# Attention heads taken in pairs: alternating matmuls on TensorE and squares summed on GpSimd

## The chip, the core and the metric

The kernel runs on one core of a Trainium2 chip. A core has TensorE (matrix products, written to eight PSUM banks of 128 x 512 float32), VectorE, ScalarE, GpSimd and the SyncE queue that issues the transfers from HBM. The metric is the time of one execution on the device, in microseconds (us), lower is better. All data are float32. A float32 matmul is stored in the trace as two records of TensorE (and two weight loads); a transpose through TensorE is one record.

## The reference, cut to what matters

One encoder layer over 256 tokens of width 1024. The change touches the first third of it, the two groups of eight heads and the norm of their outputs:

```
proj = rmsnorm(x) @ w_in                    # fq fk fv | f_logit | latents | k_rope
o_fox = attention(fq, fk, fv, causal, + c[t] - c[s])    # 8 heads, 64 wide
o_mla = attention(q_full, k_full, v, block-causal)      # 8 heads, q and k 96 wide, v 64 wide
mixed = concat(rmsnorm(o_fox) * g_fox, rmsnorm(o_mla) * g_mla)
h = x + mixed @ w_o
h = h + cross_attention(rmsnorm(h), rmsnorm(mem))       # keys, values: rmsnorm(mem) @ w_mem_kv
h = h + sum over 32 experts of gate_e * (swiglu(h_n @ w_gate_up[e]) @ w_down[e])
out = rmsnorm(h)
```

The norms of `o_fox` and `o_mla` need, for each token, the sum of squares over the 512 columns of the group. The 32 experts have 12 MB of weights each, 403 MB in all.

## The kernel before, in words

Every engine has one instruction stream, written out by hand in the order in which it is to run; engines wait for each other through semaphores. PSUM is one ring of eight banks: the list `fills()` names every filling of a bank in the order in which TensorE makes them, the n-th goes into bank n mod 8, and `wait_bank`, `wait_filled` and `wait_drained` turn a place in that list into a wait. So the list, the loop of TensorE and the loops of the engines that empty the banks must agree.

The heads run in a loop over i = 0 to 18 (HEADS is 8, there are 16 heads). At step i TensorE makes

- the scores of head i (`scores`, fills "S"). A forgetting head (i below 8) contracts 64 rows of q and k and then 40 rows that hold the decay terms (`augL`, `aug_right`). An even head has its rows at partitions 0 to 63, an odd one at 64 to 127. Each is two products, 128 queries by 128 keys and 128 by 256. A latent head contracts 96 rows in one pass.
- at even i from 2 to 16, one of eight products for the cross-attention's keys and values ("memkv", eight matmuls of 256 columns)
- the three 128 x 128 transposes of the probabilities of head i - 2 ("T")
- the weighted values of head i - 3 (`head_out`, "PV"): two matmuls with 64 weight columns, whose result lies in partitions 0 to 63 of a bank for an even head and in 64 to 127 for an odd one.

VectorE scales and masks the scores (L985), takes maxima, later divides by the sums (L997, L998), and copies memkv results (L1011). ScalarE takes the exponentials (L1312), copies the transposed probabilities to `probT`, which has two places (L1320), and from each head's PV bank writes the output into `oT_v` (L1330) and its square into `sq_v` (L1331), 64 partitions of one of eight chunks of 256 columns. `logit` has three places. GpSimd does nothing here: it sets small tiles at the start and at 228 us (L1217, L1218).

The sums of squares are matmuls with a column of ones (`square_sums`, fill "oss"): 14 of them (seven chunks, two token tiles; L631) ahead of the last head's PV and 2 after it. Then comes the output projection "wo".

SyncE issues the transfers in a fixed order, each behind a wait for the product that last used its place: the first two pieces of expert weights wait for the last memkv, the third for the last PV, others for wo, for the query projection of cross-attention, and so on; nine pieces of 2 MB are on their way before the experts' loop starts. From there a piece is loaded as soon as the experts' matmuls (L766) have read the one before it in its place.

Of the kernel before, what the change touches and what calls it, by code (L numbers as in the profile page):

```python
# [91 lines left out]
MEMKV_AT = tuple(range(2, 2 * HEADS + 1, 2))  # L92
# [8 lines left out]
def fills():  # L101
# [20 lines left out]
    for i in range(2 * HEADS + 3):  # L122
        if i < 2 * HEADS:
            order.append(("S", i))
        if i in MEMKV_AT:
            order.append(("memkv", MEMKV_AT.index(i)))
        if 2 <= i < 2 * HEADS + 2:
            order.append(("T", i - 2))
        if i >= 3:
            order.append(("PV", i - 3))  # L130
        if i == 2 * HEADS + 1:
            order.append(("oss", 0))
# [23 lines left out]
def layer_kernel(nc, A, out):  # L156

    with ExitStack() as ctx:
# [137 lines left out]
        rope_ready = sem("rope_ready")  # L296
        max_ready, exp_ready, prob_ready = sem("max_ready"), sem("exp_ready"), sem("prob_ready")
# [54 lines left out]
        def _(sp):  # L352
# [44 lines left out]
            wait_filled(sp, "memkv", len(MEMKV_AT) - 1)  # L397
            load_gate(0, 0, 0)
            load_gate(1, 0, 0)
            wait_filled(sp, "PV", 2 * HEADS - 1)  # L400
# [55 lines left out]
        def _(pe):  # L456
# [104 lines left out]
            def scores(i):  # L561

                b = wait_bank(pe, "S", i)
                parts = []
                for o, q0, n in ((0, 0, P), (P, P, S)):
                    if i < HEADS:
                        r = slice(64 * (i % 2), 64 * (i % 2) + 64)
                        a = slice(64 * (i % 2), 64 * (i % 2) + 40)
                        ls = [qfT[r, i // 2, q0:q0 + P], augL[a, i // 2, q0:q0 + P]]
                        rs = [kfT[r, i // 2, 0:n], aug_right[a, 0:n]]  # L570
                    else:
                        ls, rs = [qmT[:, i - HEADS, q0:q0 + P]], [kmT[:, i - HEADS, 0:n]]
                    parts += contract(b[:, o:o + n], ls, rs)
                product("S", i, parts)

            def head_out(i):

                wait_drained(pe, "T", i)
                b = wait_bank(pe, "PV", i)
                v = vf_v if i < HEADS else vm_v  # L580
                h, r = i % HEADS, slice(64 * (i % 2), 64 * (i % 2) + 64)
                product("PV", i, [(b[r, 0:S], v[:, 0, h * DH:(h + 1) * DH], probT[:, i % 2, 0:S], True, False),
                                  (b[r, P:S], v[:, 1, h * DH:(h + 1) * DH], probT[:, i % 2, S:S + P], False, True)])

            def square_sums(b, pairs, at):

                return [part for t in range(TT)
                        for part in contract(b[:, at + t:at + t + 1], [sq_v[:, c, t * P:(t + 1) * P] for c in pairs],
                                             [one] * len(pairs))]
# [6 lines left out]
            for i in range(2 * HEADS + 3):  # L596
                if i < 2 * HEADS:
                    if i == HEADS:
# [3 lines left out]
                    scores(i)  # L602
                if i in MEMKV_AT:

                    n = MEMKV_AT.index(i)
# [13 lines left out]
                if 2 <= i < 2 * HEADS + 2:  # L619
                    j = i - 2  # L620
                    pe.wait_ge(prob_ready, j + 1)
                    transposes("T", j, [(P * k, P, logit[:, j % 3, P * k:P * (k + 1)]) for k in range(3)])
                if i >= 3:
                    head_out(i - 3)
                if i == 2 * HEADS + 1:

                    for j in range(2 * HEADS - 2):
                        wait_drained(pe, "PV", j)
                    ss = wait_bank(pe, "oss")
                    for o, l, r, first, stop in square_sums(ss, range(0, 4), 0) + square_sums(ss, range(4, 7), 2):  # L630
                        nc.tensor.matmul(o, l, r, start=first, stop=stop)  # L631
            for i in (2 * HEADS - 2, 2 * HEADS - 1):
                wait_drained(pe, "PV", i)
            product("oss", 0, square_sums(ss, range(7, 8), 4))
# [202 lines left out]
        def _(dve):  # L837
# [165 lines left out]
            for i in range(2 * HEADS + 2):  # L1003
# [4 lines left out]
                if i - 1 in MEMKV_AT:  # L1008
                    n = MEMKV_AT.index(i - 1)
# [4 lines left out]
            link(V.tensor_scalar(o_ssq, b[:, 0:4], 1.0 / 512, EPS, ALU.mult, ALU.add))  # L1014
            V.scalar_tensor_tensor(out=o_ssq[:, 2:4], in0=b[:, 4:6], scalar=1.0 / 512, in1=o_ssq[:, 2:4], op0=ALU.mult,
                                   op1=ALU.add).then_inc(drain_sem("oss"), 1)
# [205 lines left out]
        def _(act):  # L1222
# [83 lines left out]
            for i in range(2 * HEADS + 3):  # L1306
                if i < 2 * HEADS:
# [6 lines left out]
                    last.then_inc(exp_ready, 1)  # L1314
                if 2 <= i < 2 * HEADS + 2:
# [5 lines left out]
                if i >= 3:  # L1321

                    j = i - 3
                    b = wait_filled(act, "PV", j)
                    if j == 0:
# [97 lines left out]
```

## Time and profile before

| | |
|---|---|
| median of 3 runs | 1186.54 us (1182.54 to 1188.91) |
| profiled execution, its own time | 1186.93 us |
| its span, first to last instruction | 1185.1 us |
| TensorE busy | 1126.2 us, 95% |
| VectorE, ScalarE, GpSimd busy | 238.6, 178.6, 1.1 us |
| read from HBM | 430.56 MB |
| chain that ended last | PE 72%, DMA 21%, DVE 5% |
| heads, from the first scores to the output projection | 94.43 to 163.51 us |

The profiled execution is 0.4 us above the median, and its span leaves 1.8 us outside. In the rows below, "PE" is a matmul record and "PEld" a weight load; a busy time of TensorE counts records that overlap once, and a record's duration holds its way through the array, so the pace of a series is read from the starts of two series, not from durations.

### The profile page before, as it was taken

How to read it: one execution, taken by the hardware profiler on the slowest of the kernel's cores; microseconds unless marked ns; L12 is line 12 of the kernel's file. 1: busy time of each engine (PE TensorE's matmuls, PEld its weight loads, DVE VectorE, ACT ScalarE, POOL GpSimd, SP SyncE). 2: the span in 40 equal slices, each digit the busy share in tenths (PEclk: the TensorE clock that was granted, in tenths of full speed). 3: DMA queues.
4: the chain of work that ended last, by engine and by line, in shares of the span. 5: the costliest groups of instructions: out<-in, count | busy, mean ns of one | idle time of the engine just before them, and what ended most of it. 6: DMA issues, size and time to landing. Idle time of an engine off the chain costs nothing.

```text
span 1185.1 us, 13399 instructions
## 1 busy us (share of the span) xinstructions
PE 1126.2 (95%) x5299; PEld 497.8 (42%) x5299; DVE 238.6 (20%) x635; ACT 178.6 (15%) x361; POOL 1.1 (0%) x7
## 2 busy tenths in 40 slices
PE   6999999999999999999999999999899999999986
PEld 3777756653434343433434343434232424242321
DVE  1235522331111111211111111111111111111102
ACT  2315521320101010101010110101010101010101
POOL 0000000000000000000000000000000000000000
PEclk9999999969999999999999999999999999999999
DMA  9344153259999999999999999999999999999995
GB/s 357 130 171 185 72 213 151 80 209 398 429 429 427 429 429 429 427 400 430 428 429 430 426 430 426 430 429 429 429 427 429 429 429 429 428 428 428 427 429 216
DMA packets 38013, 431.86 MB, mean 364 GB/s; under 512 B 4766, under 2 KB 4939, under 8 KB 13419
## 3 DMA queue, kind: packets, MB, share of 16 engines
q1 hardware_dynamic: 37994, 431.62, 86.6%
q8 instruction: 12, 0.20, 0.1%
q14 instruction: 7, 0.05, 0.0%
HBM read 430.56 MB, written 1.05 MB: 364 GB/s over the span
## 4 chain that ended last, share of the span: by engine, by line
PE 72%; DMA 21%; DVE 5%; issue 1%; ACT 1%; SPq 1%; DVEq 0%; ACTq 0%
PE bank L766 41%; DMA mid<-in_w_gate_up 16%; PE bank L477 13%; DMA slots<-in_w_gate_up 4%; PE bank L779 3%; PE bank L715 3%; PE bank L737 3%; PE bank L461 2%; DVE work L1183 1%; DVE work L1181 1%; DVE work L1180 1%; PE bank L812 1%; PE bank L653 1%; PE bank L664 1%; PE bank L500 1%
## 5 line engine op out<-in xcount | busy, mean ns | idle before, releaser
L766 PE MATMUL bank<-slots,work 128*64 128x512 f32 x2304 | 514.0, 597 | 11.8 <-DMA slots<-in_w_gate_up 11.8
L766 PEld LDWEIGHTS bank<-slots,work 128*64 128x64 f32 x2304 | 160.7, 137 | 345.4 <-issue 311.7
L1171 DVE TENSOR_SCALAR work<-bank 128x512 f32<-128x512 f32 x32 | 22.1, 691 | 494.9 <-PE bank L766 494.9
L766 PE MATMUL bank<-mid,work 128*64 128x512 f32 x512 | 114.1, 593 | 3.7 <-DMA mid<-in_w_gate_up 3.7
L779 PE MATMUL bank<-work 64*128 64x512 f32 x264 | 70.2, 628 | 0.7 <-ACT work L1390 0.7
L1180 DVE TENSOR_SCALAR work<-bank 128x512 f32<-128x512 f32 x32 | 22.1, 691 | 235.2 <-PE bank L766 235.2
L766 PEld LDWEIGHTS bank<-mid,work 128*64 128x64 f32 x512 | 36.0, 137 | 79.1 <-issue 67.5
L715 PE MATMUL bank<-memo,aug 128*64 128x512 f32 x256 | 66.6, 598 | 0.0
L737 PE MATMUL bank<-work,xn 128*128 128x128 f32 x512 | 66.1, 285 | 0.3 <-DVE work L1122 0.3
L737 PEld LDWEIGHTS bank<-work,xn 128*128 128x128 f32 x512 | 62.9, 201 | 2.3 <-issue 1.5
L766 PE MATMUL bank<-late,work 128*64 128x512 f32 x256 | 57.7, 592 | 0.7 <-DMA late<-in_w_gate_up 0.7
L1384 ACT ACTIVATE work<-work 128x512 f32<-128x512 f32 x32 | 20.1, 629 | 252.0 <-DVE work L1171 252.0
L1390 ACT ACTIVATE work<-bank 128x512 f32<-128x512 f32 x32 | 19.1, 597 | 250.6 <-PE bank L766 250.6
L1386 ACT ACTIVATE work<-bank 128x256 f32<-128x256 f32 x32 | 12.3, 384 | 261.0 <-PE bank L802 261.0
L477 PE MATMUL bank<-late,slots 128*128 128x256 f32 x192 | 42.7, 381 | 0.0
L477 PEld LDWEIGHTS bank<-late,slots 128*128 128x128 f32 x192 | 36.2, 190 | 5.9 <-issue 1.0
L812 PE MATMUL bank<-cst,work 128*128 128x128 f32 x128 | 21.0, 287 | 17.9 <-DVE work L1183 17.9
L766 PEld LDWEIGHTS bank<-late,work 128*64 128x64 f32 x256 | 18.3, 137 | 37.5 <-issue 36.0
L715 PEld LDWEIGHTS bank<-memo,aug 128*64 128x64 f32 x256 | 17.0, 136 | 38.9 <-issue 38.8
L477 PE MATMUL bank<-slots,late 128*128 128x340 f32 (+1 forms) x128 | 33.0, 415 | 0.0
L779 PEld LDWEIGHTS bank<-work 64*128 64x128 f32 x264 | 21.2, 185 | 27.0 <-issue 25.4
L1388 ACT ACTIVATE work<-bank 128x512 f32<-128x512 f32 x32 | 19.1, 597 | 71.4 <-PE bank L812 71.4
(188 smaller groups left out, 667.5 us busy)
## 6 DMA issues: line engine op xcount, KB each, us to landing
slots<-in_w_gate_up SPq DMA_DIRECT2D x80, 2048.0 KB, 22.6
slots<-in_w_down SPq DMA_DIRECT2D x64, 2048.0 KB, 18.9
mid<-in_w_gate_up SPq DMA_DIRECT2D x32, 2048.0 KB, 23.0
late<-in_w_gate_up SPq DMA_DIRECT2D x16, 2048.0 KB, 29.5
slots<-in_w_in SPq DMA_DIRECT2D x1, 4096.0 KB, 21.6
slots<-in_w_mem_kv SPq DMA_DIRECT2D x1, 4096.0 KB, 13.3
slots<-in_w_o SPq DMA_DIRECT2D x1, 4096.0 KB, 20.2
slots<-in_w_in SPq DMA_DIRECT2D x1, 2720.0 KB, 13.2
```

The source lines that it names most:

```text
L461: last = nc.tensor.transpose(b[0:rows, col:col + src.shape[0]], src, ident[0:src.shape[0], 0:src.shape[0]])
L477: mm = nc.tensor.matmul(o, l, r, start=first, stop=stop)
L715: nc.tensor.matmul(b[64 * n:64 * n + 64, :], chosen[:, p, 2 * u + n, :], bgu, start=True, stop=False, skip_group_check=True)
L737: mm = nc.tensor.matmul(bank[GATHER_BANK[k]][:, c * P:(c + 1) * P], xn_v[:, t, (4 * k + c) * P:(4 * k + c + 1) * P], oh[:, t, :], start=(t ...
L766: mm = nc.tensor.matmul(b[64 * n:64 * n + 64, :], lhsT(c), w[c // 4][:, c % 4, n * 512:(n + 1) * 512], start=(first and c == 0), stop=(c = ...
L779: mm = nc.tensor.matmul(bank[Y_BANK[2 * t + n]][:, :], back[r, p, t * P:(t + 1) * P], res[r, p, :], start=False, stop=False, skip_group_ch ...
L812: mm = nc.tensor.transpose(bank_a[:, j * P:(j + 1) * P], act_rows[:, j * P:(j + 1) * P], ident)
L1171: V.tensor_scalar(zg, bank[A_BANK][:, :], LIMIT, None, ALU.min).then_inc(gate_ready, 1)
L1180: chain(V.tensor_scalar(zu, bank[B_BANK][:, :], LIMIT, -LIMIT, ALU.min, ALU.max))
L1384: A_(sig, zg, ACT.Sigmoid, scale=ALPHA).then_inc(sig_ready, 1)
L1388: A_(actT.rearrange("p j h s -> p (j h s)"), bank[A_BANK][:, :], ACT.Copy).then_inc(actT_ready, 1)
L1390: A_(res[:, p, :], bank[D_BANK][:, :], ACT.Copy).then_inc(res_ready, 1)
```

## The change

TensorE's loop now runs over pairs q = 0 to 9. At a step it makes both scores of pair q, then the weighted values of pair q - 2 as one filling, the transposes of head 2q - 2, one memkv product, and the transposes of head 2q - 1. Inside a pair the matmuls alternate between the two heads. There are eight PV fillings instead of sixteen, each emptied by two ScalarE instructions over 128 partitions. GpSimd adds the squares of a group's chunks (chunks 1, 2 and 3 into 0; 5 and 6 into 4; five adds of 128 x 256), and TensorE sums chunk 0, and after the last pair chunks 4 and 7, with 6 matmuls instead of 16. The loops of VectorE and ScalarE keep their order, but memkv is copied at odd steps, one earlier than before.

```diff
-    for i in range(2 * HEADS + 3):
...
+    for q in range(HEADS + 2):
+        if q < HEADS:
+            order.extend([("S", 2 * q), ("S", 2 * q + 1)])
+        if q >= 2:
+            order.append(("PV", q - 2))
+        if 1 <= q <= HEADS:
+            order.append(("T", 2 * q - 2))
+        if q < HEADS:
+            order.append(("memkv", q))
+        if 1 <= q <= HEADS:
+            order.append(("T", 2 * q - 1))
+        if q == HEADS:
             order.append(("oss", 0))
...
+            def scores(q):
+                banks = [wait_bank(pe, "S", 2 * q + k) for k in range(2)]
                 for o, q0, n in ((0, 0, P), (P, P, S)):
+                    if q < HEADS // 2:
+                        for part in range(2):
+                            for k, b in enumerate(banks):
+                                at = 64 * k
+                                l = (qfT[at:at + 64, q, q0:q0 + P], augL[at:at + 40, q, q0:q0 + P])[part]
+                                r = (kfT[at:at + 64, q, 0:n], aug_right[at:at + 40, 0:n])[part]
+                                mm = nc.tensor.matmul(b[:, o:o + n], l, r, start=(part == 0), stop=(part == 1))
...
+            def pair_out(q):
+                for k in range(2):
+                    wait_drained(pe, "T", 2 * q + k)
+                b = wait_bank(pe, "PV", q)
...
+                for c, cols, src in ((0, slice(0, S), slice(0, S)), (1, slice(P, S), slice(S, S + P))):
+                    for k in range(2):
+                        r = slice(64 * k, 64 * k + 64)
+                        mm = nc.tensor.matmul(b[r, cols], v[:, c, (h + k) * DH:(h + k + 1) * DH], probT[:, k, src],
+                                              start=(c == 0), stop=(c == 1))
...
                     ss = wait_bank(pe, "oss")
+                    pe.wait_ge(squares_ready, 3)
+                    for o, l, r, first, stop in square_sums(ss, (0,), 0):
                         nc.tensor.matmul(o, l, r, start=first, stop=stop)
+            pe.wait_ge(squares_ready, 5)
+            wait_drained(pe, "PV", HEADS - 1)
+            product("oss", 0, square_sums(ss, (4, 7), 2))
...
+            for group in range(2):
+                for k in range(3 - group):
+                    for q in ((4 * group, 4 * group + 1) if k == 0 else (4 * group + k + 1,)):
+                        wait_drained(pool, "PV", q)
+                    if k:
+                        pool.wait_ge(squares_ready, 3 * group + k)
+                    total = sq_v[:, 4 * group, :]
+                    nc.gpsimd.tensor_tensor(total, total, sq_v[:, 4 * group + k + 1, :], ALU.add).then_inc(squares_ready, 1)
...
+                if i >= 4 and i % 2 == 0:
+                    q = (i - 4) // 2
+                    b = wait_filled(act, "PV", q)
...
+                    A_(oT_v[:, q, :], b[:, 0:S], ACT.Copy, scale=gT[:, g:g + 1])
+                    A_(sq_v[:, q, :], b[:, 0:S], ACT.Square).then_inc(drain_sem("PV", q), 1)
                 if 2 <= i < 2 * HEADS + 2:
...
                     if j >= 2:
-                        wait_filled(act, "PV", j - 2)
+                        wait_filled(act, "PV", j // 2 - 1)
                     A_(probT[:, j % 2, 0:384], b[:, 0:384], ACT.Copy).then_inc(drain_sem("T", j), 1)
```

TensorE among the forgetting heads, before: one step of the loop. L477 records over `late` and `aug` are scores, over `work,mid` weighted values, over `late,slots` memkv; L461 transposes.

```order
L477 MATMUL bank7<-late 128x128
L477 MATMUL bank7<-aug,slots 128x128
L477 MATMUL bank7<-late 128x256
L477 MATMUL bank7<-aug,slots 128x256
L477 MATMUL bank0<-late,slots 128x256 x8
L461 MATMUL bank1<-cst,work 128x128 x3
L477 MATMUL bank2<-work,mid 64x256
L477 MATMUL bank2<-work,mid 64x128
```

The same place after the change (L573 scores, L592 weighted values, L463 transposes, L479 memkv).

```order
L573 MATMUL bank5<-late 128x128
L573 MATMUL bank6<-late 128x128
L573 MATMUL bank5<-aug,slots 128x128
L573 MATMUL bank6<-aug,slots 128x128
L573 MATMUL bank5<-late 128x256
L573 MATMUL bank6<-late 128x256
L573 MATMUL bank5<-aug,slots 128x256
L573 MATMUL bank6<-aug,slots 128x256
L592 MATMUL bank7<-work,mid 64x256 x2
L592 MATMUL bank7<-work,mid 64x128 x2
L463 MATMUL bank0<-cst,work 128x128 x3
```

Two heads' scores now alternate between two banks (and two halves of the rows), and one bank takes the values of two heads.

TensorE at the end of the heads, before, from the last memkv to the output projection.

```order
L477 MATMUL bank1<-slots,late 128x256 x8
L461 MATMUL bank2<-cst,work 128x128 x3
L477 MATMUL bank3<-work,mid 64x256
L477 MATMUL bank3<-work,mid 64x128
L461 MATMUL bank4<-cst,work 128x128 x3
L477 MATMUL bank5<-work,mid 64x256
L477 MATMUL bank5<-work,mid 64x128
L631 MATMUL bank6<-cst,xn 128x1 x14
L477 MATMUL bank7<-work,mid 64x256
L477 MATMUL bank7<-work,mid 64x128
L477 MATMUL bank6<-cst,xn 128x1 x2
L477 MATMUL bank0<-slots,memo 128x512 x4
```

And after the change.

```order
L479 MATMUL bank1<-slots,late 128x256 x8
L463 MATMUL bank2<-cst,work 128x128 x3
L592 MATMUL bank3<-work,mid 64x256 x2
L592 MATMUL bank3<-work,mid 64x128 x2
L463 MATMUL bank4<-cst,work 128x128 x3
L463 MATMUL bank5<-cst,work 128x128 x3
L645 MATMUL bank6<-cst,xn 128x1 x2
L592 MATMUL bank7<-work,mid 64x256 x2
L592 MATMUL bank7<-work,mid 64x128 x2
L479 MATMUL bank6<-cst,xn 128x1 x4
L479 MATMUL bank0<-slots,memo 128x512 x4
```

One more set of transposes stands behind the last memkv, the values of two pairs follow it without scores in between, and the long series with ones is gone.

ScalarE at the end, after the change: copies of transposes (L1351), a pair's output and square (L1344, L1345).

```order
L1351 ACTIVATE work<-bank2 128x384
L1344 ACTIVATE memo<-bank3,gT 128x256
L1345 ACTIVATE xn<-bank3 128x256
L1351 ACTIVATE work<-bank4 128x384
L1351 ACTIVATE work<-bank5 128x384
L1344 ACTIVATE memo<-bank7,gT 128x256
L1345 ACTIVATE xn<-bank7 128x256
```

The emptying of a pair stands ahead of the copy of the next head's transposes; before, a head's emptying stood behind it.

## Rows read from the trace of the kernel before

**Rows 1.** The page, DMA share in 40 slices of the span.

```profile
DMA  9344153259999999999999999999999999999995
```

**Rows 2.** Stretches: length, busy PE, PEld, DVE, ACT, POOL, granted clock, DMA share, GB/s.

```profile
122.10:151.70 29.60, 29.60 (x153) 23.18 (x152) 16.41 (x61) 17.24 (x56) 0.00 (x0) 1.00 0.19 71
...
245.00:266.00 21.00, 20.66 (x56) 11.03 (x58) 3.60 (x15) 1.66 (x2) 0.00 (x0) 0.52 0.37 156
266.00:760.00 494.00, 484.30 (x2376) 184.84 (x2374) 83.18 (x198) 49.40 (x79) 0.00 (x0) 1.00 1.00 424
760.00:1103.00 343.00, 325.43 (x1563) 117.73 (x1560) 52.09 (x127) 33.20 (x52) 0.00 (x0) 1.00 1.01 428
```

**Rows 3.** The chain that ended last, one piece late in the experts' loop.

```profile
881.34 31.94 DMA mid<-in_w_gate_up
```

**Rows 4.** Timeline of the SyncE queue: the first refill of the experts' loop.

```profile
267.05 11.41 SPq L386 DMA_DIRECT2D slots<-in_w_gate_up  x4
```

**Rows 5.** Timeline of TensorE, forgetting heads: start, us, line, shape, records.

```profile
104.00 0.48 PE L477 MATMUL bank<-late 64*128 64x128 f32 x2
...
105.51 3.72 PE L477 MATMUL bank<-late,slots 128*128 128x256 f32 x16
109.07 0.49 PE L461 MATMUL bank<-cst,work 128*128 128x128 f32 x3
109.49 0.86 PE L477 MATMUL bank<-work,mid 128*64 128x256 f32 x4
110.28 0.48 PE L477 MATMUL bank<-late 64*128 64x128 f32 x2
```

**Rows 6.** The same, first record of the scores, and first behind three heads.

```profile
94.43 0.48 PE L477 MATMUL bank<-late 64*128 64x128 f32 x2
...
97.25 0.48 PE L477 MATMUL bank<-late,slots 128*128 128x256 f32 x1
```

**Rows 7.** Line L477 from 94.40 to 97.4: records, durations in ns, forms.

```profile
L477 PE MATMUL bank<-late x12: 269/374/378, 94.4 to 96.5; 64*128 64x128 f32 x6, 64*128 64x256 f32 x6
L477 PE MATMUL bank<-aug,slots x12: 270/322/377, 94.8 to 96.9; 40*128 40x128 f32 x6, 40*128 40x256 f32 x6
```

**Rows 8.** The chain: experts' matmuls (L766), and the results' scatter (L779).

```profile
289.74 6.87 PE bank L766 x32
296.61 1.92 PE bank L779 x8
```

**Rows 9.** Timeline of TensorE, latent heads.

```profile
129.52 0.92 PE L477 MATMUL bank<-work 96*128 96x128 f32 x4
130.28 3.62 PE L477 MATMUL bank<-slots,late 128*128 128x256 f32 x16
133.73 0.49 PE L461 MATMUL bank<-cst,work 128*128 128x128 f32 x3
```

**Rows 10.** Timeline of TensorE, end of the heads.

```profile
155.29 0.49 PE L461 MATMUL bank<-cst,work 128*128 128x128 f32 x3
...
157.78 3.29 PE L631 MATMUL bank<-cst,xn 128*128 128x1 f32 x28
161.00 0.86 PE L477 MATMUL bank<-work,mid 128*64 128x256 f32 x4
162.78 0.87 PE L477 MATMUL bank<-cst,xn 128*128 128x1 f32 x4 [0.92 <-ACT xn L1331]
163.51 5.07 PE L477 MATMUL bank<-slots,memo 128*128 128x512 f32 x8
```

**Rows 11.** Timeline of ScalarE, end of the heads.

```profile
157.38 0.49 ACT L1320 ACTIVATE work<-bank 128x384 f32<-128x384 f32 x1
...
161.90 0.47 ACT L1330 ACTIVATE memo<-bank,gT 64x256 f32<-64x256 f32 x1 [3.27 <-PE bank L477]
```

**Rows 12.** Timeline of GpSimd.

```profile
228.08 0.31 POOL L1217 MEMSET work<- 128x256 f32 x1 [227.24 <-PE bank L477]
```

**Rows 13.** One microsecond of TensorE: length, busy, granted clock, DMA share, GB/s.

```profile
163.00:164.00 1.00, 1.00 (x5) 0.50 1.03 442
```

More of the change, by code:

```diff
@@ L576, in head_out @@
[L576 to L585, printed above, removed]
+                    if q < HEADS // 2:
[5 more added lines that the diff above has]
+                                mm = nc.tensor.matmul(b[:, o:o + n], l, r, start=(part == 0), stop=(part == 1))
+                                if part == 1 and o == P:
+                                    mm.then_inc(fill_sem("S", 2 * q + k), 1)
+                    else:
+                        for k, b in enumerate(banks):
+                            h = 2 * q + k - HEADS
+                            mm = nc.tensor.matmul(b[:, o:o + n], qmT[:, h, q0:q0 + P], kmT[:, h, 0:n], start=True, stop=True)
+                            if o == P:
+                                mm.then_inc(fill_sem("S", 2 * q + k), 1)
@@ L587, in square_sums @@
+            def square_sums(b, chunks, at):
                 return [part for t in range(TT)
-                        for part in contract(b[:, at + t:at + t + 1], [sq_v[:, c, t * P:(t + 1) * P] for c in pairs],
-                                             [one] * len(pairs))]
+                        for part in contract(b[:, at + t:at + t + 1], [sq_v[:, c, t * P:(t + 1) * P] for c in chunks],
+                                             [one] * len(chunks))]
             for i in range(4):
@@ L595, in _, with turn @@
             pe.wait_ge(aug_ready, 2)
-            for i in range(2 * HEADS + 3):
-                if i < 2 * HEADS:
-                    if i == HEADS:
+            def turn(j):
+                pe.wait_ge(prob_ready, j + 1)
+                transposes("T", j, [(P * k, P, logit[:, j % 3, P * k:P * (k + 1)]) for k in range(3)])
+            for q in range(HEADS + 2):
+                if q < HEADS:
+                    if q == HEADS // 2:
                         for j in range(4):
@@ L618, in _ @@
                     product("memkv", n, parts)
[L619 to L628, printed above, removed]
+                if 1 <= q <= HEADS:
+                    turn(2 * q - 1)
+                if q == HEADS:
                     ss = wait_bank(pe, "oss")
-                    for o, l, r, first, stop in square_sums(ss, range(0, 4), 0) + square_sums(ss, range(4, 7), 2):
+                    pe.wait_ge(squares_ready, 3)
+                    for o, l, r, first, stop in square_sums(ss, (0,), 0):
                         nc.tensor.matmul(o, l, r, start=first, stop=stop)
-            for i in (2 * HEADS - 2, 2 * HEADS - 1):
-                wait_drained(pe, "PV", i)
-            product("oss", 0, square_sums(ss, range(7, 8), 4))
+            pe.wait_ge(squares_ready, 5)
+            wait_drained(pe, "PV", HEADS - 1)
+            product("oss", 0, square_sums(ss, (4, 7), 2))
             pe.wait_ge(loaded["w_o"], 16)
@@ L1002, in _ @@
                 wait_filled(dve, "mkT", i)
-            for i in range(2 * HEADS + 2):
+            for i in range(2 * HEADS + 1):
                 if i < 2 * HEADS:
@@ L1013, in _ @@
             b = wait_filled(dve, "oss")
[L1014 to L1016 removed]
+            V.tensor_scalar(o_ssq, b[:, 0:4], 1.0 / 512, EPS, ALU.mult, ALU.add).then_inc(drain_sem("oss"), 1)
             wait_drained(dve, "oss")
```

56 lines of the change are left out of this document (18 added, 38 removed).

## The prediction, made before the changed kernel was run

> **What bounds the kernel now.** I read the transfers first. The DMA engines are full from about a quarter of the span on and half idle ahead of it [rows 1]. The stretches say it sharper: 424 and 428 GB/s from 266 us on, a share of 0.19 while the latent heads run, 0.37 just ahead of the experts' loop [rows 2]. Late in the loop the chain waits 31.94 us in one piece for a transfer [rows 3]. So the end hangs on when this full stream begins: the first refill is issued at 267.05 us [rows 4]; 183 of the 192 pieces of 2.097 MB are still to come, 383.8 MB at 428 GB/s are 897 us, which leads to 1164 us, and some 21 us of work for the last expert and the output follow. The stream begins when the first expert's first half has been used, which is TensorE work with everything ahead of it. Ahead of 266 us TensorE is the engine that is always busy (29.60 of 29.60 us, VectorE 16.41 and ScalarE 17.24, [rows 2]) and the DMA has room. So a microsecond saved for TensorE among the heads should start the stream a microsecond sooner and end the kernel a microsecond sooner, although the experts' loop itself is bound by DMA.
>
> The heads occupy TensorE from the first scores at 94.43 us [rows 6] to the output projection at 163.51 us [rows 10]. The terms below are all of that stretch, against the profiled execution's own 1186.93 us, which is 0.4 us above the median.
>
> **Weighted values.** One head takes 0.79 us (109.49 to 110.28, [rows 5]). An unshared record of 256 columns streams in 3.45 / 16 = 0.216 us [rows 9], so its 2 records of 256 and 2 of 128 columns are 0.65 us, and 0.14 us is change-over. Where matmuls with 64 weight columns alternate between the halves of a bank, 32 records of 512 columns pass in 6.87 us, 0.215 each [rows 8]: twice the unshared pace. The pairs are written in just this form. A pair is then 0.65 us and one change-over, 0.79 us where two heads took 1.58; eight pairs save 6.3 us. Bounds: no overlap at all, only one change-over less per pair, 1.1 us; no change-over left, 7.4 us. I take 6.3, since the experts' rows are the same form, only longer.
>
> **Scores of the forgetting heads.** One takes 1.51 us (104.00 to 105.51, [rows 5]). But the first three stand behind each other without other work between them, and they need only 2.82 us together (94.43 to 97.25, [rows 6]), with 24 records [rows 7], 0.1175 us each: heads 0 and 1 lie in different halves of the rows and already overlap there, without alternation. Before, the eight cost 2.82 + 5 x 1.51 = 10.37 us. A pair of 16 records at 0.1175 is 1.88 us, four are 7.52; saved 2.85 us. Note that the first pair gains nothing. Bounds: if alternation gave no more than separate heads, 4 x 3.02 = 12.08, a loss of 1.7; if only the columns counted, half of 8 x 0.108 + 8 x 0.216 is 1.30 us a pair, 5.20 in all, a gain of 5.2. I take the value of the first three heads, which are the same instructions. Their pace is near that of the records with ones, which have one column and a full set of weights (3.22 / 28 = 0.115 us, [rows 10]), so I read it as the pace of weight loads.
>
> The Trainium skill, TensorEngine Tiling (Array Packing), Key Properties, says that different tiles can run LdWeights and Matmul in parallel. By that rule the weight loads of the two row halves would not queue behind each other and a pair would go at the 1.30 us of its columns; by the rows it needs 1.88. The rows are of this very work, so the sum goes by them.
>
> **Scores of the latent heads** contract 96 rows and can't share the array. One takes 0.76 us [rows 9], with 0.43 us for its two long records and about 0.11 for each short one and for the change-over. A pair has one change-over less: 0.86 + 0.44 + 0.11 = 1.41 instead of 1.52, saved 0.45 us over four pairs (bounds 0 and 0.9).
>
> **Products of keys and values.** Behind forgetting scores they take 3.56 us [rows 5], behind work over all rows 3.45 [rows 9]. Four of them now stand behind transposes: 0.4 us (bounds 0 and 0.8).
>
> **Sums of squares.** 28 records took 3.22 us and 4 took 0.73 [rows 10]. Now there are 12 of 0.115, 1.38 us: saved 2.57 us (bounds 2.2 and 2.6). The adds on GpSimd have no row before. A fill of 128 x 256 took 0.31 us [rows 12]; with two reads and a write it may be one to three times that, 0.31 to 0.93 us. Only the last add can matter: it starts when the seventh pair is emptied and is wanted when the eighth is, some 2.9 us later, and it is hidden at either bound.
>
> The Trainium skill, GPSIMD Engine Reference, Elementwise — side-by-side cycle accounting, gives about 2.6 cycles an element for this add, which at its 1.2 GHz would be about 0.55 us, an estimate from that page; hidden too.
>
> **New waits.** In the loop a pair's values now wait for the copy of its second transposes, which starts when the step before ends. The copy takes 0.49 us [rows 11] and a hand-over about 0.1, and the next scores cover 1.41 to 1.88 us: nothing to pay, spare 0.8. VectorE's work is 16.41 / 4 = 4.1 us for two heads, ScalarE's 4.3, now about 0.85 less by the shared emptying; a step will be 1.41 + 0.79 + 0.42 + 3.45 + 0.42 = 6.5 us for latent heads and 7.0 for forgetting ones, so both engines keep up. At the end this cover is gone. After the last product and transposes (0.42 us) the seventh pair waits for the copy: 0.55 us. The eighth pair waits for ScalarE, which has to empty the seventh (0.88 us from 161.90 to TensorE's next record at 162.78, [rows 10, 11]) and then make two copies of 0.49, 1.86 us, while TensorE has two sets of transposes and 4 records with ones, 1.3 us: 0.55 us more. The last wait of 0.92 us [rows 10] stays. Cost 1.1 us (bounds 0.5 and 2.2). SyncE's waits for the last product and for the last values move forward with these; its other issues keep their place in the order.
>
> **Sum.** 6.3 + 2.85 + 0.45 + 0.4 + 2.57 - 1.1 = 11.5 us. 1186.93 - 11.5 = 1175.4 us.
>
> **The rivals.**
> - *Halves don't overlap when two accumulations share a bank in short matmuls.* For it: the experts' records are 512 columns long, these 256 and 128. Against: the pace in [rows 8]. Values save 1.1 instead of 6.3: 1180.6 us.
> - *Weight loads of the two row halves in parallel*, the rule of the array-packing page, as a mechanism here: alternation gives each half time to load. Forgetting scores save 5.2 instead of 2.85, 1173.1 us. Against it: [rows 6, 7], where the halves overlapped and the pace stayed that of the loads. For it: there the heads were not alternated matmul by matmul.
> - *A pair's chain becomes the bound.* Both heads' scores now arrive at once, and ScalarE takes the second head's exponentials before it copies. If that eats the spare 0.8 us and 0.5 more at seven steps, 3.5 us are lost: 1178.9 us. Against it: the shares above.
> - *The gain doesn't reach the end.* The pieces of weights could come too late for an earlier loop. The heads gain, the stream starts as before, 1187 us. Against it: DMA was idle for most of the time ahead of 267 us [rows 2].
> - *Slower: the granted clock falls and stays.* At 163 us the clock was 0.50 (1.2 GHz) after the series with ones and the wait of 0.92 us [rows 10, 13], and from 245 to 266 us it was 0.52 on average although TensorE was busy for 20.66 of 21 us [rows 2]. The change adds two short waits at the same place. Low clock costs half of its length; to end over 0.5% above 1187, it would have to hold for 2 x (11.5 + 5.9) = 35 us more than before. If it held through the output projection and cross-attention up to 245 us, some 80 us, the loss is 40 us: 1215 us. Against it: before, it came back after a few microseconds in the same kind of work. The opposite, that the fall at 163 us goes away with the series, would give back under 2 us and lies within the range, as does another length of the low stretch at 245 us.
>
> **How the numbers follow.** Forecast as summed: 0.70. Halves not overlapping: 0.08. Parallel loads: 0.07. Chain as the bound: 0.06. Gain lost on the way: 0.05. Slower by the clock: 0.04. The predicted time is 1175.4 us. Each single bound lies between 1171 (the weight loads' case with the fall of the clock gone) and 1181 (values without overlap), and the three runs of before lay 6 us apart; 1171 to 1181 holds what I want of 8 in 10. A measurement can tell about 0.5%, 5.9 us. Faster by more than that: forecast, parallel loads, chain and some of the case at 1180.6, 0.86; within it 0.10; slower 0.04.
>
> **What would show it.** A pair's values in about 0.8 us; a pair's forgetting scores in about 1.9, latent in 1.4; steps of 7.0 and 6.5 us without idle time of TensorE; from the last product to the output projection about 6.6 us, with three waits of 0.5 to 0.9; the output projection at about 152 us and the first refill at about 256; the experts' loop as long as before. Wrong would be: pair values near 1.4 us, waits for ScalarE or VectorE inside the loop, a wait for GpSimd, low clock between 152 and 235 us, or a stream that starts earlier but ends no earlier.

## The result, and the profile after

The changed kernel takes 1167.66 us (median of 4 runs, 1165.54 to 1174.24) against 1184.79 us for the kernel before in the same comparison: a ratio of 0.986, 95% interval 0.982 to 0.990, 17.1 us faster. Forecast were 11.5 us, 1175.4 us in a range of 1171 to 1181. The direction was right; the time lies below the range.

The profiled execution took 1165.54 us (span 1163.7 us), 21.4 us less than the profiled one of before. It splits like this:

| stretch | before | after | difference |
|---|---|---|---|
| start to first scores | 94.43 | 94.67 | +0.24 |
| first scores to output projection | 69.08 | 55.55 | -13.53 |
| output projection to first refill | 103.54 | 95.68 | -7.86 |
| first refill to end of the span | 918.05 | 917.80 | -0.25 |

The timeline of TensorE after: the first record of the scores, which answers to [rows 6], and one step among the forgetting heads, which answers to [rows 5]. Columns: start, us, line, shape, records.

```profile
94.67 0.49 PE L573 MATMUL bank<-late 64*128 64x128 f32 x4
...
105.19 0.49 PE L463 MATMUL bank<-cst,work 128*128 128x128 f32 x3
105.61 0.49 PE L573 MATMUL bank<-late 64*128 64x128 f32 x4
105.94 0.39 PE L573 MATMUL bank<-aug,slots 40*128 40x128 f32 x4
106.16 0.60 PE L573 MATMUL bank<-late 64*128 64x256 f32 x4
106.60 0.60 PE L573 MATMUL bank<-aug,slots 40*128 40x256 f32 x4
107.13 0.87 PE L592 MATMUL bank<-work,mid 128*64 128x256 f32 x8
107.93 0.55 PE L463 MATMUL bank<-cst,work 128*128 128x128 f32 x3
108.31 3.62 PE L479 MATMUL bank<-late,slots 128*128 128x256 f32 x16
111.77 0.49 PE L463 MATMUL bank<-cst,work 128*128 128x128 f32 x3
...
118.67 1.48 PE L579 MATMUL bank<-work 96*128 96x128 f32 x8
120.07 0.87 PE L592 MATMUL bank<-work,mid 128*64 128x256 f32 x8
```

Two heads' scores take 1.52 us (105.61 to 107.13), their values 0.80, latent scores 1.40 (118.67 to 120.07), and no idle time of TensorE stands between. The end of the heads, same view; it answers to [rows 10]:

```profile
143.83 0.49 PE L463 MATMUL bank<-cst,work 128*128 128x128 f32 x3
144.95 0.87 PE L592 MATMUL bank<-work,mid 128*64 128x256 f32 x8 [0.63 <-issue]
145.75 0.87 PE L463 MATMUL bank<-cst,work 128*128 128x128 f32 x6
146.46 0.50 PE L645 MATMUL bank<-cst,xn 128*128 128x1 f32 x4
147.47 0.87 PE L592 MATMUL bank<-work,mid 128*64 128x256 f32 x8 [0.50 <-ACT work L1351]
149.27 1.09 PE L479 MATMUL bank<-cst,xn 128*128 128x1 f32 x8 [0.93 <-ACT xn L1345]
150.22 20.32 PE L479 MATMUL bank<-slots,memo 128*128 128x512 f32 x43
```

The three waits are 0.63, 0.50 and 0.93 us, from the last product to the output projection 6.4 us. The SyncE queue's first refill, which answers to [rows 4], comes 21.15 us earlier:

```profile
245.90 11.41 SPq L388 DMA_DIRECT2D slots<-in_w_gate_up  x4
```

And the stretches (length, busy PE, PEld, DVE, ACT, POOL, granted clock, DMA share, GB/s), which answer to [rows 2]:

```profile
150.22:154.00 3.78, 3.78 (x6) 1.69 (x7) 0.34 (x2) 0.41 (x2) 0.00 (x0) 0.57 1.02 429
...
232.00:236.00 4.00, 3.62 (x18) 3.10 (x18) 2.16 (x13) 1.21 (x2) 0.00 (x0) 0.57 1.00 430
236.00:245.90 9.90, 9.90 (x46) 4.66 (x46) 1.38 (x2) 0.45 (x1) 0.00 (x0) 1.00 0.34 143
245.90:1163.00 917.10, 874.68 (x4244) 325.92 (x4240) 150.66 (x352) 94.00 (x151) 0.00 (x0) 1.00 0.99 420
```

The DMA stream is full from the first refill to the end in both kernels, for the same 918 us, so what TensorE gains ahead of it reaches the end. But TensorE gained in two places. The work between output projection and first refill is the same in both kernels, and it went 7.86 us faster, because the low clock ahead of the experts' loop lasted some 3.5 us (within 232 to 236 us) where it had lasted 21 us in [rows 2]. That is no work of the heads. The experiments had to tell how much of the 17.1 us is heads, how much clock, and whether the change has a hand in the clock.

### The profile page after: what moved, and what is told of

Its sections match the earlier page's. It is cut to its first block, busy times and chain, and to the rows that moved or that the text cites. A ratio compares the mean times of both kernels' runs of the same rounds, so it can differ in the third digit from the quotient of the medians.

```text
span 1163.7 us, 13347 instructions
## 1 busy us (share of the span) xinstructions
PE 1104.1 (95%) x5279; PEld 484.5 (42%) x5279; DVE 240.3 (21%) x634; ACT 171.9 (15%) x345; POOL 4.8 (0%) x12
## 4 chain that ended last, share of the span: by engine, by line
PE 71%; DMA 21%; DVE 5%; issue 1%; ACT 1%; SPq 1%; DVEq 0%; ACTq 0%
PE bank L780 42%; DMA mid<-in_w_gate_up 16%; PE bank L479 11%; DMA slots<-in_w_gate_up 4%; PE bank L793 3%; PE bank L729 3%; PE bank L751 3%; PE bank L463 2%; DVE work L1195 1%; DVE work L1193 1%; DVE work L1192 1%; PE bank L826 1%; PE bank L667 1%; PE bank L502 1%; PE bank L678 1%
## 5 line engine op out<-in xcount | busy, mean ns | idle before, releaser
L479 PE MATMUL bank<-late,slots 128*128 128x256 f32 x192 | 42.5, 380 | 0.0
L479 PEld LDWEIGHTS bank<-late,slots 128*128 128x128 f32 x192 | 36.2, 190 | 5.2 <-issue 0.3
L479 PE MATMUL bank<-slots,late 128*128 128x340 f32 (+1 forms) x128 | 32.9, 414 | 0.0
## 6 DMA issues: line engine op xcount, KB each, us to landing
slots<-in_w_in SPq DMA_DIRECT2D x1, 2720.0 KB, 13.1
```

Source lines behind the costliest of these rows:

```text
L479: mm = nc.tensor.matmul(o, l, r, start=first, stop=stop)
```

## The experiments

### Is the low clock a draw, and does the idle time at the router bring it?

A draw means here that the length of the low clock differs between executions of one and the same program. Each kernel was run again, and both with five matmuls over constants in front of TensorE's wait for the router's selection:

```diff
+            b = wait_bank(pe, "rank")
+            for k in range(5):
+                nc.tensor.matmul(b[:, 256:512], ident, tri[:, 0, :], start=True, stop=True)
             pe.wait_ge(sel_ready, 1)
-            b = wait_bank(pe, "rank")
```

> The kernel before, unchanged, run again so that each of its executions shows its own clock. Theory D (draw): the low-clock stretch ahead of the experts' loop has a length that differs from execution to execution in both kernels (21 us in the one profiled before, 3.4 us in the one profiled after), so the runs here should spread over some 6 us, and time and mean clock should go together: a mean clock of 0.988 near 1187, 0.993 near 1182, 0.996 near 1178. Rival C (changed by the change): in the kernel before the stretch is always about 21 us, so the mean clock is 0.988 in every run and the times lie within 2 us of 1186.

> The changed kernel, unchanged. Theory D: the same spread as the kernel before, ratio about 0.989 once both are sampled evenly (the heads' 13.3 us alone: 1186.9 - 13.3 = 1173.6 at a mean clock of 0.988; 0.996 near 1165.5). Rival C: the ratio stays at 0.986 or lower, and the mean clock is higher than that of the kernel before in nearly every run.

> The kernel before plus five matmuls of 256 columns over constants, written to unused columns of the bank for the ranks and read by nobody, in front of TensorE's wait for the router's selection (at 241 to 244 us, where it sat idle for 1.8 us). If the idle time there is what brings the clock down, the stretch at 1.2 GHz ahead of the experts' loop is gone, some 10 us of the profiled execution's time are saved (refill at 257 instead of 267 us) and the spread between runs shrinks to 2 us: about 1176. If the fall has another cause (the router's 32-column matmuls ahead of it), the stretch stays and the time is as before, 1183 to 1189.

> The changed kernel plus the same five matmuls. With the stretch gone in both, the difference to before_fill is the heads' share alone. Theory D: 13.3 us, so about 1163 where before_fill is at 1176. Rival C (the change itself moves the clock): before_fill and after_fill differ by 13.3 us too, but this kernel gains next to nothing over the changed kernel while before_fill gains 8 to 10 us. If the matmuls don't keep the clock up, no gain in either.

Measured, median (lowest to highest), mean granted clock of the runs:

| kernel | us | clock |
|---|---|---|
| before_again, 12 runs | 1182.63 (1180.64 to 1191.10) | 0.984 to 0.994 |
| after_again, 5 runs | 1166.01 (1165.79 to 1168.02) | 0.991 to 0.996 |
| before_fill, 12 runs | 1180.49 (1177.29 to 1182.74) | 0.994 to 0.996 |
| after_fill, 5 runs | 1164.65 (1163.77 to 1165.13) | 0.996 to 0.999 |

Nine runs of before_again lie at 1180.6 to 1183.0, and three at 1188.6 to 1191.1 with a clock of 0.984 to 0.986. Of the four first runs of the changed kernel one took 1174.24 us at a clock of 0.988, the others 1165.5 to 1167.7. So there is a draw in both kernels, worth some 8 us, and theory D was right in that. The profiled execution of before, with 21 us of low clock and 1186.93 us, had an unlucky draw of some 4 us against the usual 1182.6. With the five matmuls no run of either kernel has the time and clock of the long stretch: filling TensorE's wait of 1.8 us at the router is enough to keep it away, with the router's own matmuls unchanged. Here is the profiled execution of before_again, which is the longest of its twelve, and then of before_fill (length, busy PE, granted clock, DMA share, GB/s):

```profile
160.00:171.00 11.00, 10.08 (x29) 0.53 1.00 427
171.00:175.00 4.00, 4.00 (x10) 1.00 0.33 139
240.00:246.00 6.00, 4.80 (x36) 0.99 1.00 369
246.00:269.00 23.00, 21.46 (x62) 0.50 0.42 178
```

```profile
160.00:171.00 11.00, 10.08 (x29) 0.53 1.00 426
171.00:175.00 4.00, 4.00 (x10) 1.00 0.36 152
240.00:246.00 6.00, 5.63 (x40) 1.00 1.01 369
246.00:269.00 23.00, 22.23 (x116) 1.00 0.72 292
```

But two things went against theory D. The ratio of the two kernels stayed at 0.9865 (interval 0.985 to 0.988), 16.6 us, not the heads' 13.3. And the fillers gained 2.1 and 1.4 us, not 8 to 10: most runs have a shorter stretch there, as their times and clocks say. The first line of each fence shows what I had missed: another low stretch, at the end of the heads, from 160 to 171 us, 10 us long, where the profiled execution of before had only 3.4 us. The changed kernel has some 3.5 us there in the traces of after, after_again and after_fill, and none in those of the three reordered versions further down, whose end is the same. So this stretch too has no fixed length: in the kernel before it differs between executions of one program. What has to be found is what makes it long.

### What prolongs the low clock at the end of the heads?

First the GpSimd part alone: taken out of the changed kernel, and put alone into the kernel before.

```diff
                 if q == HEADS:
                     ss = wait_bank(pe, "oss")
-                    pe.wait_ge(squares_ready, 3)
-                    for o, l, r, first, stop in square_sums(ss, (0,), 0):
+                    for j in range(HEADS - 1):
+                        wait_drained(pe, "PV", j)
+                    for o, l, r, first, stop in square_sums(ss, range(0, 4), 0) + square_sums(ss, range(4, 7), 2):
                         nc.tensor.matmul(o, l, r, start=first, stop=stop)
```

> The changed kernel without its GpSimd part: 14 matmuls with ones (28 records) ahead of the last pair's values and 2 behind them, as in the kernel before. Direct cost by records: 24 more at 0.115 us ahead of the last values less the wait of 0.50 us there, 4 fewer behind: +1.8 us. Theory L (the series of one-column matmuls prolongs the low clock at the end of the heads): that low stretch, 3.4 to 4.3 us in the traces after, grows to 10 us in part of the runs, as in the kernel before, and the median is 3 to 5 us above the changed kernel's 1166.0: 1169 to 1171, with a mean clock of 0.993 or lower. Rival: the series doesn't matter for the clock, 1167.8, clock 0.996.

> The kernel before with the GpSimd part of the change alone: heads still one by one, five adds on GpSimd, 12 records with ones instead of 32. Direct by records 2.3 us, less 0.4 us for a wait on the last transposes that the series hid: 1.9 us off 1182.9, 1181.0. Theory L: the low stretch at 160 to 171 us stays at 3.4 us in every run, and some 2 us more come off the median: near 1179. Rival: only the direct part.

squares_on_pe took 1169.50 us, 3.5 us above after_again, with clocks of 0.993 and 0.994 in five of six runs; in its trace the clock is 0.58 from 150 to 157 us and 0.85 from 157 to 160, some 7 us of low clock (length, busy PE, granted clock, DMA share, GB/s):

```profile
150.00:157.00 7.00, 6.16 (x22) 0.58 1.01 428
157.00:160.00 3.00, 3.00 (x7) 0.85 1.01 431
```

The heads' stretch of this trace is 57.92 us against 55.55, so 2.4 of the 3.5 us are direct, and 1.1 are left for the clock. In the other direction, before_gpsimd_squares took 1176.31 us where the kernel before took 1181.92 beside it: 5.6 us, far over the direct 1.9, with a clock of 0.996 or 0.997 in nine of twelve runs. By its trace the heads' stretch is 66.73 us instead of 69.08, so 2.35 us are direct, and the rest goes with the clock, which is low for some 3.5 us where before_again has 10:

```profile
160.00:171.00 11.00, 10.08 (x27) 0.84 1.00 427
```

(The interval of its ratio, 0.9959 with 0.9935 to 0.9983, is widened by two runs at 1184 and 1186 us at a clock of 0.988.) Both runs are as theory L says, the first by a small margin. They don't tell yet whether it is the series with ones or the waits around it. The trace of before_again speaks for the series: the clock fell at 160.5 us, inside it and before any wait (the series, then one microsecond with the clock):

```profile
158.21 4.08 PE L631 MATMUL bank<-cst,xn 128*128 128x1 f32 x28
```

```profile
160.00:161.00 1.00, 1.00 (x9) 0.75 0.92 393
```

To test it, the series was left in its place and only made wider:

```diff
-                        for part in contract(b[:, at + t:at + t + 1], [sq_v[:, c, t * P:(t + 1) * P] for c in pairs],
-                                             [one] * len(pairs))]
+                        for part in contract(b[:, 80 * (at + t):80 * (at + t) + 80],
+                                             [sq_v[:, c, t * P:(t + 1) * P] for c in pairs],
+                                             [one.to_broadcast([P, 80])] * len(pairs))]
```

> The kernel before, with the column of ones read 80 times over in each matmul of the sums of squares: the same sums, the same number of records and the same weight loads at 0.115 us, but 80 columns stream through the array instead of one. Theory L2 (the low clock at the end of the heads lasts up to 10 us because the series of 28 records streams nearly nothing): the stretch at 160 to 171 us is 3.4 us or gone in every run, and the median falls by some 2 to 4 us from 1182 to about 1179, with no other edit. Rival (it is the waits for ScalarE around the series, or the weight loads, that bring the clock down): nothing changes, 1182, a mean clock of 0.991 to 0.994 as before.

> The changed kernel with its squares back on TensorE, and 80 columns of ones per matmul. squares_on_pe came to 1169.5 where the changed kernel is at 1166.0; by the trace 2.4 us of this lie in the heads' stretch (57.92 against 55.55 us), the rest in the length of the low clock (6.9 against 3.5 us). Theory L2: low clock as short as in the changed kernel, about 1168.0. Rival: 1169.5 again.

before_wide_ones took 1179.08 us against 1181.94 beside it, 2.9 us less, and its low stretch is gone. TensorE has the same 28 records in 3.28 us, the same waits, and 1.00 of the clock:

```profile
158.36 3.35 PE L632 MATMUL bank<-cst,xn 128*128 128x80 f32 x28
```

```profile
160.00:171.00 11.00, 10.08 (x41) 1.00 1.01 429
```

This gain is at the edge of the noise: the interval of its ratio is 0.9958 to 1.0, as five of its twelve runs lie at 1182.0 to 1187.6 us with a clock of 0.989 to 0.992, and nothing fills the wait at the router in this version. The last of the experiments, which fills that wait too, settles it. Waits and weight loads are the same in number and length, so the rival, that they alone bring the long stretch, is out: theory L2 holds. squares_on_pe_wide shows the same at the heads' end (clock 1.00 from 150 to 157 us, against 0.58 in squares_on_pe), yet its median is 1172.09 us, above the 1168.0 expected. Four of its six runs were at 1170.4 to 1174.2 us with clocks of 0.989 to 0.992, two at 1166.3 and 1167.5 with 0.997. Its trace has the long stretch at the router:

```profile
231.00:253.00 22.00, 21.49 (x66) 0.53 0.40 169
```

By time and clock the long stretch was drawn three or four times in six here, and three times in twelve in before_again. Whether what stands ahead changes how often it is drawn can't be told from so few runs, and what decides it is not settled.

### Is it the alternation that lets two heads overlap?

> The changed kernel, but inside a pair of forgetting heads each block's two matmuls of one head stand together (head 0 part 1 and 2, then head 1 part 1 and 2) instead of alternating one by one. A pair took 1.52 us after, 1.88 were predicted from three heads in a row before. Theory W (weight loads of one half run beside those of the other only when the heads alternate matmul by matmul): 1.7 to 1.9 us a pair, output projection 0.8 to 1.4 us later than 150.2. Theory Q (TensorE takes work for the other half ahead by itself within some distance): 1.52 us as before. If there were no overlap at all: 3.0 us a pair, 6 us later.

> The changed kernel, but a pair's weighted values head by head (256 and 128 columns of head 0, then of head 1) instead of alternating. Alternating took 0.80 us a pair. If overlap of column halves needs alternation one by one: A 0.43 + 0.22 and then B, with the first long one of B beside the short one of A, about 1.2 to 1.3 us a pair, output projection 3.5 us later for eight pairs. If TensorE overlaps them in this order too: 0.8 to 0.9, no shift. If nothing overlaps, 1.43: 5 us later.

> The changed kernel with no alternation at all: inside a pair head 0's four score matmuls and then head 1's, and the same for the weighted values. What stays is that the two heads stand next to each other. After values in turn (0.81 us a pair against 0.80) and score parts in turn (1.61 against 1.52) I expect 1.9 us for a pair of forgetting scores, as for the first heads before, and 0.8 us for values: heads' stretch 57.0 instead of 55.55 us and 1167.5. If adjacency were not what matters, scores would be at 3.0 and values at 1.4 us a pair: 66 us and 1177.

scores_in_turn and values_in_turn were run once each (1163.76 and 1163.62 us), so only their traces are used. The edits swap the loops, here that of the values; heads_whole does the same for whole heads:

```diff
-                for c, cols, src in ((0, slice(0, S), slice(0, S)), (1, slice(P, S), slice(S, S + P))):
-                    for k in range(2):
+                for k in range(2):
+                    for c, cols, src in ((0, slice(0, S), slice(0, S)), (1, slice(P, S), slice(S, S + P))):
```

scores_in_turn, timeline of TensorE: 1.61 us for a pair (104.98 to 106.59), between the two theories, 1.52 and 1.7 to 1.9.

```profile
104.98 0.50 PE L573 MATMUL bank<-late 64*128 64x128 f32 x4
...
106.59 0.87 PE L592 MATMUL bank<-work,mid 128*64 128x256 f32 x8
```

values_in_turn: 0.81 us (106.33 to 107.14), against 0.80 with alternation.

```profile
106.33 0.88 PE L592 MATMUL bank<-work,mid 128*64 128x256 f32 x8
107.14 0.55 PE L463 MATMUL bank<-cst,work 128*128 128x128 f32 x3
```

heads_whole: 2.06 us for two whole heads' scores (107.35 to 109.41), somewhat over the 1.9 expected, then 0.81 for the values.

```profile
107.35 0.48 PE L573 MATMUL bank<-late 64*128 64x128 f32 x2
...
109.41 0.88 PE L588 MATMUL bank<-work,mid 128*64 128x256 f32 x8
110.22 0.55 PE L463 MATMUL bank<-cst,work 128*128 128x128 f32 x3
```

The expectation that values need alternation (1.2 us) was wrong: two heads next to each other are enough. For a pair of forgetting scores most of the gain on 3.0 us comes from standing next to each other; alternation against whole heads is worth another 0.54 us, nearly all of which matmuls alternating two by two reach as well. For values it is worth nothing. Why the two differ is not shown. By the traces heads_whole's stretch is 57.73 us, 2.2 us over the changed kernel; it took 1168.19 us, 2.2 us above after_again's 1166.01, a distance between two comparisons and to be read with care.

### Does it add up, and is there a faster version?

The last runs take low clock out altogether. after_fill_twice adds four matmuls over constants in the three waits at the end of the heads:

```diff
+            def keep_busy(n):
+                for _ in range(n):
+                    nc.tensor.matmul(ss[:, 256:512], ident, tri[:, 0, :], start=True, stop=True)
...
+                if q >= HEADS:
+                    keep_busy(1)
...
+            keep_busy(2)
             pe.wait_ge(squares_ready, 5)
```

> The changed kernel with the five matmuls over constants at the router and four more, of 256 columns each, in the three waits at the end of the heads (0.63, 0.50 and 0.93 us), into unused columns of the bank for the sums. Nobody reads them. If these waits hold the clock down, the low stretch at 150 to 154 us goes (1.7 us) and the median is 1163, 1.5 us below after_fill. If the fillers outlast the waits, up to 0.3 us each is lost, 1165; if the fall has another cause, 1164.7 as after_fill.

> The kernel before with both causes of low clock taken out: 80 columns of ones in the sums of squares, and the five matmuls over constants at the router, read by nobody. Its mean clock should be 0.997 or more in every run, the spread between runs 3 us or less. The low clock then plays no part, and the distance to the changed kernel without low clock (after_fill_twice_b) is what the heads themselves give: 69.08 - 55.55 = 13.5 us by the traces, of which the wide ones leave 0.3 less. So about 1177 here. If the distance is 16 us or more, the heads save something later on that I don't see; if it is under 11, part of the heads' gain is lost on the way to the end.

> after_fill_twice again, beside before_wide_ones_fill on the same chip: 1163.9, mean clock 0.997 to 0.999.

after_fill_twice took 1163.88 us, its ratio to the kernel before 0.983 (0.980 to 0.986), clocks of 0.997 to 0.999, and TensorE kept the full clock throughout the end of the heads. The gain on after_fill's 1164.65 is 0.8 us, half of what was expected and between two comparisons. Run again, it took 1163.26 us (0.9825, 0.979 to 0.986): the fastest version here that was run more than once, ahead of both kernels.

before_wide_ones_fill took 1176.34 us with clocks of 0.997 to 0.999. Its stretches in the trace, at the heads' end and at the router (length, busy PE, granted clock, DMA share, GB/s):

```profile
150.00:171.00 21.00, 20.08 (x104) 1.00 0.57 222
228.00:269.00 41.00, 39.86 (x200) 1.00 0.61 241
```

This is the clear test of the wide ones: with the wait at the router filled in both, before_fill took 1177.3 to 1182.7 us with clocks of 0.994 to 0.996, and before_wide_ones_fill 1175.7 to 1178.9 us. Their medians are 4.1 us apart, though from two comparisons, and the intervals of their ratios to the kernel before, 0.997 to 0.999 and 0.992 to 0.996, don't meet.

The heads in the traces of before_wide_ones_fill and of after_fill_twice_b, first scores and output projection:

```profile
97.31 0.49 PE L477 MATMUL bank<-late 64*128 64x128 f32 x2
...
166.21 2.35 PE L477 MATMUL bank<-slots,memo 128*128 128x512 f32 x5
```

```profile
94.90 0.49 PE L573 MATMUL bank<-late 64*128 64x128 f32 x4
...
150.38 17.84 PE L479 MATMUL bank<-slots,memo 128*128 128x512 f32 x41
```

They take 68.90 and 55.48 us, 13.4 less. The distance of the medians, measured beside each other, is 1176.34 - 1163.26 = 13.1 us, where 13.5 less 0.3 was expected. With the clock out of the way, the heads' gain is all there is, and all of it arrives. In before and after as they are, 16.6 to 17.1 us were measured; the 3.5 to 4 us on top are low clock. The distance of before_fill and after_fill, where only the router is filled, is 1180.49 - 1164.65 = 15.8 us; so some 2.7 us of the 3.5 belong to the end of the heads, where the change cut the series with ones from 28 records to 4 and 8, and the rest to the router. This split is a difference of medians from two comparisons and is good to about 1 us.

## Why the prediction missed

Two terms failed. The scores of the forgetting heads were priced by heads in another order than the change gives them, and the low clock at the end of the heads was taken to last 3.4 us in every execution and so priced at under 2 us. Besides, the base was an execution with an unlucky draw, 2.1 us too high.

**Where the kernel is bound, and that the gain passes through**: right. The stream of transfers started earlier and lasted the same 918 us.

**Weighted values**: 0.80 us a pair, 0.79 predicted; 6.24 us saved, 6.3 predicted. The reason given, alternation as in the experts' matmuls, was not what mattered: values_in_turn, one head after the other, has the same pace (0.81).

**Scores of the forgetting heads**: this term was mis-sized. 1.88 us a pair were taken from the first three heads; 1.52 were measured, so 10.37 - 6.08 = 4.3 us saved instead of 2.85. The three heads stood whole beside each other, and heads_whole, which has that order in pairs, takes 2.06. What failed is the step "I take the value of the first three heads, which are the same instructions": the same instructions in another order. A record took 1.52 / 16 = 0.095 us, below the 0.115 that I had read as the pace of weight loads. The Trainium skill's rule in TensorEngine Tiling (Array Packing), Key Properties, that different tiles can run weight loads and matmuls in parallel, points the right way here, since 1.52 is less than 1.88; the 1.30 us that it was worked out to was not reached.

**Latent scores, keys and values**: 0.45 and 0.2 us against 0.45 and 0.4. **Sums of squares**: 12 records in about 1.5 us, right; the adds on GpSimd take 0.72 to 0.76 us, inside the bounds. The 0.55 us that was worked out from the Trainium skill, GPSIMD Engine Reference, Elementwise — side-by-side cycle accounting, was too low by a quarter. The last add ends 1.9 us before TensorE needs it. **Waits**: 0.63 and 0.50, right. What is left over of the 13.5 us, some 0.9 us, lies with the transposes, which now mostly take 0.33 to 0.42 us to the next work instead of 0.42 to 0.48, and had no term.

**The base**: the sum was made against an execution of 1186.93 us and its nearness to the median of three was taken as good enough. Of 12 runs of the same kernel nine took 1180.6 to 1183.0 us. The stretch of [rows 2] at a clock of 0.52 was in the rows, and it was called a length that may vary; that most executions have a much shorter one could not be seen from one profile. In the comparison that gives the result the kernel before was at 1184.79 us, 2.1 us below the base.

**The clock at the end of the heads**: this is the other term that failed, and the largest miss. The prediction had the fall at 163 us going away as an upside of "under 2 us", worked out from an execution in which it lasted 3.4 us. In others it lasts 10 us, and there the shorter series gives back the difference, 3.4 us of time. Together: 1175.4 less 2.1 for the base, 2.0 for the heads, and 3.4 for this, is 1167.9, against the measured 1167.66. That it comes so near is in part luck: the sum was made afterwards, the medians are of four runs each, and the draws at the router, which differ between the two sets, are in it only through the base.

**The rivals.** Halves not overlapping, the chain as the bound, the gain lost on the way and the slower case by a lasting low clock are refuted by the timeline after. Parallel weight loads came about in part: 4.3 us saved, between the 2.85 of the sum and the 5.2 of this rival.

## What to carry to other kernels

Matmuls on different halves of the array overlap when they merely stand next to each other, so look first at what separates them; alternating them one by one or two by two brought a further 0.5 us for a pair of scores here, and nothing for values, so try both. A profiled execution has one draw of the clock: run the kernel before a dozen times and look at the clock of each before taking its stretches as terms. A long series of matmuls with one column is dear beyond its own time if the granted clock stays low for long behind it; here reading the column 80 times over left the series at 3.28 us against 3.22, and won 2.9 us in the median, 4.1 where the router's draw was out of the way.

## What the runs showed of the hardware that was not expected

A GpSimd add can hold up VectorE. The negation of two numbers takes 0.17 us in every head of the kernel before (L990, 168 to 169 ns), and up to 0.68 us after (L1004), where it meets an add. VectorE and GpSimd of the changed kernel:

```profile
122.95 0.68 DVE L1004 TENSOR_SCALAR small<-small 128x2 f32<-128x2 f32 x1
123.55 0.15 DVE L1010 RECIPROCAL small<-small 128x2 f32<-128x2 f32 x1
```

```profile
122.88 0.73 POOL L1235 TENSOR_TENSOR xn<-xn 128x256 f32<-128x256 f32 x1 [5.12 <-ACT xn L1345]
```

It ends just with the add. The Trainium skill, SBUF — State Buffer, SBUF: two separate sides, says that a GpSimd instruction and a VectorE instruction in one of its 2-port modes share a pair of ports as an exclusive lock, held for the whole instruction; the trace agrees, with 0.5 us lost at each of two adds and 0.3 us, in the scaling of the probabilities (L1011, 0.57 instead of 0.28 us), at two more. It costs nothing here: none of TensorE's three waits is for VectorE.

The other surprise is the clock while TensorE is nearly always busy. In before_again it stayed at 0.50 for 23 us with TensorE busy for 21.46 of them, and rose only some 5 us into the experts' matmuls; in the changed kernel it rose after 3.5 us, ahead of them, with the same instructions. Which of the two happens was not found out.
